# Moving the combinations of an opening seven-product tile ahead of the next tile's sums

## The edit

Three edits. VectorE, in the first S tile of parts 1 and 2: `lead("sum1")` and `lead("sum2")` come behind the first two combinations, and `low(0)` comes ahead of `lead("sum4")`. ScalarE, in part 0: the two casts of the third tile's weights come in tile 0 (ahead of the second difference's rounding, `t_head(l, f, 1)`) and in tile 1 (ahead of `t_head(l, f, 2)`), where both stood later in tile 1. TensorE: five more filler products of the identity ahead of the second feed-forward sub-layer of layer 1.

```diff
-BUSY = {0: 17, 2: 8, 5: 3}
+BUSY = {0: 17, 2: 8, 5: 8}
...
+        def opens_part(key):
+
+            return EARLY[key][0] == ROW_11
+
...
                         t_head(l, f, 0)
                         high(0)
                         high(1)
+                        cast(l, stage, 2, SUM_1)
                         t_head(l, f, 1)
                     elif start and slot == 1:
                         silu(0)
                         silu(1)
+                        cast(l, stage, 2, SUM_4)
                         t_head(l, f, 2)
-                        cast(l, stage, 2, SUM_1)
                         high(0)
-                        cast(l, stage, 2, SUM_4)
                         high(1)
...
-                        lead("sum1")
-                        lead("sum2")
+                        if not opens_part(key):
+                            lead("sum1")
+                            lead("sum2")
                         dve.wait_ge(early_full, early(key, SUM_2))
                         dve.wait_ge(p1_copied, before + 1)
                         v.tensor_tensor(u2[:], gate_bank(1), p1[:], ALU.add).then_inc(combined, 1)
                         dve.wait_ge(early_full, early(key, SUM_3))
                         dve.wait_ge(combined, 5 * before + 1)
                         v.tensor_tensor(u3[:], gate_bank(0), u2[:], ALU.add).then_inc(combined, 1)
+                        if opens_part(key):
+                            lead("sum1")
+                            lead("sum2")
                         lead("low2")
...
                         prod(0)
-                        lead("sum4")
-                        low(0)
+                        if opens_part(key):
+                            low(0)
+                            lead("sum4")
+                        else:
+                            lead("sum4")
+                            low(0)
```

## The program it belongs to

```python
def _swiglu(h, wg, wu, wd):
    return (jax.nn.silu(h @ wg) * (h @ wu)) @ wd
...
    x = x + 0.5 * mod[:, :, 2] * _swiglu(pre(x, 0), P['ffn_wg'][l, 0], P['ffn_wu'][l, 0], P['ffn_wd'][l, 0])
    ...
    x = x + 0.5 * mod[:, :, 8] * _swiglu(pre(x, 2), P['ffn_wg'][l, 1], P['ffn_wu'][l, 1], P['ffn_wd'][l, 1])
```

## Baseline

| | before |
|---|---|
| median of three runs | 2517.33 us (2516.96 to 2518.22) |
| profiled execution, its own time | 2517.25 us |
| span of the profiled execution | 2514.8 us |
| PE busy | 2465.9 us (98%) |
| DVE busy | 1640.3 us (65%) |
| ACT busy | 1046.4 us (42%) |
| POOL busy | 1008.7 us (40%) |
| mean granted TensorE clock | 0.999 |

### Its profile

How to read it: one execution, slowest core, us unless ns; L and a number is a source line. 1 busy time by engine, 2 the same in 40 slices (tenths; PEclk the granted TensorE clock), 3 DMA queues, 4 the chain that set the end, 5 groups by cost and what they waited for, 6 DMA issues and landing times. The chain is left out here.

```text
span 2514.8 us, 59172 instructions
## 1 busy us (share of the span) xinstructions
PE 2465.9 (98%) x23812; PEld 2338.1 (93%) x23812; DVE 1640.3 (65%) x3406; ACT 1046.4 (42%) x1986; POOL 1008.7 (40%) x768
## 2 busy tenths in 40 slices
PE   6999999999999999999999999999999999999999
PEld 4999998999988999999999999989998899899999
DVE  5677683377884466858666858635778824859493
ACT  3434343333465343434443434443344643435252
POOL 3443445333313444444444444443342235344443
PEclk9999999999999999999999999999999999999999
DMA  7353526322213424423532433552232135122232
GB/s 273 122 181 119 174 101 217 145 69 93 98 60 109 167 96 135 163 98 109 188 116 89 179 118 135 185 216 69 69 104 69 60 118 185 68 94 100 94 108 93
DMA packets 112645, 313.56 MB, mean 125 GB/s; under 512 B 19132, under 2 KB 45802, under 8 KB 95226
## 3 DMA queue, kind: packets, MB, share of 16 engines
q1 hardware_dynamic: 103424, 290.60, 33.5%
q10 hardware_dynamic: 8970, 19.44, 2.1%
HBM read 299.56 MB, written 10.66 MB: 123 GB/s over the span
## 5 line engine op out<-in xcount | busy, mean ns | idle before, releaser
L1090 POOL TENSOR_TENSOR w_lo<-raw,w_hi 128x512 fp32r<-128x512 f32 (+1 forms) x440 | 551.1, 1278 | 904.3 <-ACT w_hi L1221 875.8
L1097 POOL TENSOR_TENSOR w_lo<-raw,w_hi 128x512 fp32r<-128x512 f32 x228 | 331.0, 1466 | 447.0 <-ACT w_hi L1258 447.0
L2706 PE MATMUL bank<-h_hi,w_hi 128*128 128x260 f32 (+1 forms) x1312 | 380.7, 290 | 4.1 <-POOL w_lo L1109 3.5
L1221 ACT CAST w_hi<-raw 128x1024 fp32r<-128x1024 f32 (+2 forms) x164 | 216.5, 1320 | 384.9 <-PE bank L2708 271.6
L2707 PE MATMUL bank<-h_hi,w_lo 128*128 128x260 f32 (+1 forms) x1312 | 369.6, 282 | 0.0
L2708 PE MATMUL bank<-h_lo,w_hi 128*128 128x260 f32 (+1 forms) x1312 | 369.3, 281 | 0.0
L2853 PE MATMUL bank<-t_hi,w_hi 128*128 128x260 f32 x1216 | 345.7, 284 | 7.5 <-DVE u L2156 4.5
L2707 PE MATMUL bank<-mid_hi,w_lo 128*128 128x260 f32 x1232 | 348.6, 283 | 0.0
L2706 PE MATMUL bank<-mid_hi,w_hi 128*128 128x260 f32 x1232 | 348.6, 283 | 0.0
L2708 PE MATMUL bank<-mid_lo,w_hi 128*128 128x260 f32 x1232 | 347.3, 282 | 0.0
L2855 PE MATMUL bank<-t_hi,w_lo 128*128 128x260 f32 x1216 | 343.9, 283 | 0.0
(11 more groups left out here) (398 smaller groups left out, 6241.9 us busy)
## 6 DMA issues: line engine op xcount, KB each, us to landing
raw<-in_w SPq DMA_DIRECT2D x120, 1024.0 KB, 4.9
raw<-in_w SPq DMA_DIRECT2D x128, 512.0 KB, 4.1
ada_ring<-in_ada SPq DMA_DIRECT2D x68, 256.0 KB, 5.5
ada_ring<-in_ada SPq DMA_DIRECT2D x48, 320.0 KB, 5.3
raw<-in_w SPq DMA_DIRECT2D x32, 384.0 KB, 3.2
ada_ring<-in_ada SPq DMA_DIRECT2D x48, 192.0 KB, 5.2
ada_low<-in_ada SPq DMA_DIRECT2D x20, 256.0 KB, 4.8
out_y<-x ACTq DMA_DIRECT2D x4, 1040.0 KB, 13.9
```

The costliest lines, as they stand in the source:

```text
L1090: last = pool.tensor_tensor(w_lo[j][:, cols], raw[j][:, cols], w_hi[j][:, cols].bitcast(F32), ALU.subtract)
L1097: pool.tensor_tensor(place(w_lo, l, stage, slot, piece), src, place(w_hi, l, stage, slot, piece).bitcast(F32), ALU.subtract).then_inc(sema ...
L1221: s.copy(w_hi[j][:, 0:n], raw[j][:, 0:n]).then_inc(head_split[j], 1)
L2706: mm(out, wh(wb), xh(xb), start=(n == 0), stop=False)
```

## A guess before measuring

TensorE, busy 98% of the span, was taken to bound the kernel. Opening tiles 1.5 plus casts 2.8, fillers nothing, made 4.3 us off 2517.3: 2513.0 us, range 2509.5 to 2516.8.

## Timing with the edit

The changed kernel took 2532.06 us (median of three runs, 2530.58 to 2533.15) where the kernel before took 2517.33 (2516.96 to 2518.22): a difference of the medians of 14.7 us. The changed kernel is slower, and outside the range that was forecast.

What follows compares the result with a forecast made beforehand.

Steps and rivals of the forecast that it cites:

- 1.5 us of TensorE's pauses in the opening tiles: Opening seven-product tiles: of 4.5 us waiting for the second combination plus 0.9 us for bank 0, 1.5 us counted as kept.
- The pause that was aimed at: Opening tiles: TensorE waits four times for the second combination, 4.5 us together; swapping the order frees about 1.1 us each.
- this way to a slower end: Eight opening tiles: delayed difference and late sums hold TensorE up about 0.8 us each, giving about 2523 us; slower: chance 0.05.
- all slower ends together: Whole kernel: chance 0.05 of a slower run, beside 0.36 for faster by over 0.2% and 0.59 for within 0.2%.
- 0.9 us of waits for bank 0: TensorE's waits for bank 0, 0.9 us, added to the opening tiles' 4.5 us before counting 1.5 as kept.
- the low part ahead of the fourth sum would give some back: Opening tiles: this order and VectorE's small gaps return some of the postponed time; no separate size given.
- 2.5 to 3 us from the earlier casts: Third tile in part-0 stages: of 3.5 us waiting for GpSimd's low parts, 2.5 to 3 us counted as kept.
- The pause for GpSimd's low parts: Third tile of part-0 stages: TensorE waits 3.5 us in all for GpSimd's low parts, which earlier casts should shorten.
- VectorE's wait for the delayed rounding: Part 0: the cast ahead of the second difference's rounding delays VectorE by part of its 1.05 us, estimated 0.4 us.
- The fillers at nothing: Ahead of the last normalised tile: clock already at 1.00 and TensorE waits for the normalisation anyway, so no gain counted.

## Review

### Why the prediction was wrong

The main cause: in the eight opening tiles (the first seven-product tile of each part 1 and part 2) the two sums for the next tile, put behind the two combinations, lengthened VectorE's path to the next tile, and there VectorE, not TensorE, sets the pace. With VectorE's edit alone the kernel took 2527.91 us beside 2519.03 of the kernel before; with the same order but the two sums cut to 16 of 512 columns it took 2519.37 beside 2518.62.

**The forecast that 1.5 us of TensorE's pauses in the opening tiles would be kept, since VectorE would come to the next tile's combinations at nearly the same time as before.** This is the step that failed, in sign. VectorE came to them 0.75 to 0.95 us later in part 1 and 1.7 to 2.1 us later in part 2, and by that much these stages became longer. The pause that was aimed at, TensorE's wait for the second combination in the four opening tiles of part 1 (1.0 to 1.4 us each), did vanish. But I took the moved work as postponed and no more than that, and put nothing in the sum for what VectorE would then wait for itself. From the first combination to the next tile's second VectorE's path grew by 2.1 to 2.2 us in each of the eight tiles (10.95 to 13.12 us in the last), which is more than the earlier start of the first combination:
- In part 2 the first combination started only 0.07 to 0.37 us earlier, because VectorE then has to wait 0.88 to 1.18 us for the third early product (4.1 us over four such tiles in the changed kernel). The sums had filled most of that time; behind the combinations they are paid for in full. There had been no pause of TensorE over 0.1 us in these tiles to gain from, and their stages became 1.7 to 2.1 us longer.
- In part 1, where the sums had filled no idle time, the first combination started 1.2 to 1.3 us earlier. But in all eight tiles the low part of the second sum now follows that sum at once, so VectorE waits 0.74 us for ScalarE's rounding, which had gone on beneath the combinations. The stages of part 1 became 0.75 to 0.95 us longer, and TensorE gave its gain back ahead of the next tile's second product and at that tile's combination (1.1 and 0.3 us in three of the stages, 0.65 and 0.69 in the first).

Together 3.4 + 7.3 = 10.7 us by the traces. With the small sums the path grew by 1.0 to 1.1 us only, and the same subtraction gives the stages to within 0.1 us: from 0.0 to 0.3 us shorter in part 1, 0.7 to 1.0 us longer in part 2.

The prediction named this way to a slower end, sums that come late in eight tiles at 0.8 us each (6.4 us, so 2523.7 us, which it gave as 2523), but gave all slower ends together a chance of 0.05. A row that it quoted, VectorE busy 12.68 of 13 us, was the evidence for it: a pause of TensorE behind an engine as loaded as itself was not saved by letting that engine do the same work later.

The sum also counted as part of these pauses 0.9 us of waits for bank 0. They were not in the tiles that the edit touches: three of the four (0.6 us) stood in the fourth tile of part 0, one (0.27 us) in the third tile of a part-1 stage.

**The forecast that the low part ahead of the fourth sum would give some back.** It gave nothing: with this swap alone the kernel took 2517.92 us beside 2519.03 (ratio 0.9999, 0.9990 to 1.0009). In its trace the low part ran about 1 us earlier, but behind the opening tiles TensorE had waited for it no more than 0.1 us.

**The forecast of 2.5 to 3 us from the earlier casts.** This failed in sign too. The pause for GpSimd's low parts (3.5 us) did vanish, but with the casts alone the kernel took 2521.64 us beside 2519.03, a loss of 2.6 us. What the forecast left out is what the earlier casts let GpSimd do: it now runs all four low parts of the third tile in one go beside four of VectorE's operations on token differences (the timeline of GpSimd and VectorE in the last part-0 stage, of the changed kernel and then of the kernel before: start us, us, engine, line, operation, shapes, count, idle before):

```profile
2180.08 6.92 POOL L1113 TENSOR_TENSOR w_lo<-raw,w_hi 128x512 fp32r<-128x512 f32 x4 [4.26 <-ACT w_hi L1249]
...
2182.91 4.76 DVE L2067 SCALAR_TENSOR_TENSOR t_tmp<-scaled,mod,t_tmp 128x252 f32<-128x252 f32 x4
```

```profile
2169.93 1.65 DVE L2063 SCALAR_TENSOR_TENSOR t_tmp<-scaled,mod,t_tmp 128x252 f32<-128x252 f32 x4
...
2173.81 2.87 POOL L1109 TENSOR_TENSOR w_lo<-raw,w_hi 128x512 fp32r<-128x512 f32 x2 [9.86 <-ACT w_hi L1245]
```

VectorE's four operations (L2067, L2063 before) took 4.76 us instead of 1.65. VectorE's wait for the delayed rounding, which I had put at 0.4 us, was 0.26. Part of the overlap was only moved, since the four operations of the next difference fell from 3.73 to 1.69 us, but by the end of the second tile VectorE was 2.2 us later relative to the stage's start, and 0.7 us later when it freed bank 0 in the third tile. TensorE had come 1.25 us earlier to that bank and waited 2.17 us, where it had waited 0.21. The Trainium skill, "SBUF — State Buffer", section "SBUF: two separate sides", says that VectorE with two SBUF inputs and GpSimd reading SBUF lock each other out of a shared pair of ports for a whole instruction. The trace agrees in this: the scaled difference with its two SBUF inputs went from 0.48 to 1.51 us in three of the four operations of each stage, and the combinations, one of whose inputs lies in PSUM, took 0.41 to 0.44 us throughout. That this overlap is the cause of the loss in part 0 rests on the two traces; no run took the overlap away alone.

**The fillers at nothing.** This was right as far as the runs can tell: the whole change without the five fillers took 2532.64 us (ratio 1.0056, 1.0039 to 1.0072), with them 2532.06 (1.0049, 1.0035 to 1.0063). The first product behind the fillers came 11.87 us later than before (2163.50 instead of 2151.63), and so did the normalisation's statistics on VectorE (2158.51 instead of 2146.64).

The sum: by their ratios VectorE's edit (1.0042) and the casts (1.0012) make 1.0054, and the change was measured at 1.0049 and, without the fillers, 1.0056. By the medians they make 8.9 + 2.6 = 11.5 us, beside 14.7 and, without the fillers, 14.0; whether the 2.5 to 3.2 us between are a cost of the two edits together is open. The clock is a candidate: the profiled run of the changed kernel lost some 1.55 us twice at half clock in part 0, that of the version without fillers once, that of the casts alone not at all. How often it does so in the other runs is not shown.

### What to carry to other kernels

Where the engine that another waits for is as loaded as the other, putting its work later moves the pause and may uncover waits that the old order had filled; here only taking work off its path gave the time back (2519.37 us with the sums made small, 2527.91 with them whole). Before moving an operation out of a slot, look at what the engine would do in that slot without it (here: wait 0.88 to 1.18 us for a product) and at what follows the operation in its new place (here: a rounding of another engine, 0.74 us). Then add up the engine's path from one hand-over to the next, in the old order and the new: here the difference, less the earlier start, gave the loss of a stage to within 0.1 us. And check what an earlier start lets run beside the critical engine: the price may be paid in longer instructions there rather than in a wait.

### What the runs showed of the hardware

- The price of VectorE and GpSimd running side by side is hard to dodge: filling an idle 0.74 us of VectorE with the third sum shortened its path by 0.16 us at most, since instructions behind it now met GpSimd's and grew by about as much (the fourth sum 1.74 instead of 0.68 us).
- TensorE's granted clock fell from 1.00 to 0.50 (1.2 of 2.4 GHz) about 0.5 and 0.9 us after the ends of two 2.17 us waits, for some 3 us each, in the profiled run of the changed kernel; in that of the whole change without the fillers it fell behind one of two such waits, and with the casts alone (2.14 and 2.16 us) it stayed at 1.00 behind both.
- A wait that the profile puts down to GpSimd (8.4 us) was in fact VectorE's release of a bank; the end of VectorE's instruction 0.15 us ahead of TensorE's start, at all eight such waits, told the two apart.
